# Squares of the output projection's norms summed on GpSimd with weight slots asked for ahead; seven squares summed in the down projections

## The edit

The norm of `w_out_phase` goes from `norm_square` to `norm_sum`, with the additions and the split on GpSimd instead of VectorE and an accumulator in a region that attention has done with. Six squares (kc 0 to 5) are added up there. In the down projections seven squares (kc 0 to 6) are added up instead of six, still on VectorE. The loads of the first three weight slots of the next phase are put into GpSimd's queue at the start of `w_out_phase`, ahead of its additions. The look at the next tile's x starts one weight slot earlier (5 instead of 6).

```diff
--- before.py
+++ after.py
@@ -240,6 +240,9 @@
         ATT = areg[:, 16512:20608].rearrange("p (c t) -> p c t", c=4)
         vw = areg[:, 12416:16512].bitcast(F32).rearrange("p (k t) -> p k t", k=4)
 
+        def acc_ap(s):
+            return areg[:, 16512 + s * 1024:16512 + (s + 1) * 1024].bitcast(F32)
+
         def za_off(m):
             return 20608 + m * 2048 if m < 4 else (m - 4) * 2048
 
@@ -281,6 +284,7 @@
         B_mg = [[Buf(f"mg{m}{s}") for s in range(2)] for m in range(8)]
         B_vw = [Buf(f"vw{i}") for i in range(4)]
         B_ucarry = Buf("ucarry")
+        B_acc = [Buf("acc0"), Buf("acc1")]
         B_t16 = Buf("t16")
         B_const = Buf("const")
         B_bias = Buf("bias")
@@ -342,7 +346,11 @@
 
         nslot = [0]
 
+        asked = {}
+
         def load_slot(name):
+            if name in asked:
+                return asked.pop(name)
             o, n = SLOT_OFF[name]
             i = nxt("ring", RING_SLOTS)
             nslot[0] += 1
@@ -436,7 +444,7 @@
                     done()
             put_late(qi, lag + 1, ones_mm)
 
-        def norm_sum(src, sbuf, kc, b, lag, acc, st, done=None):
+        def norm_sum(src, sbuf, kc, b, lag, acc, st, done=None, eng="dve", top=5):
             aap, abuf = acc
             if kc == 0:
                 P.op("act", (lambda e: e.activation(out=aap, in_=src, func=AF.Square)), reads=[sbuf], writes=[abuf])
@@ -457,19 +465,19 @@
                      reads=[rbuf, B_ones], writes=[B_bank[b]])
 
             def add():
-                P.op("dve", (lambda e: e.tensor_tensor(out=aap, in0=aap, in1=sqt[:, qi, :], op=ALU.add)),
+                P.op(eng, (lambda e: e.tensor_tensor(out=aap, in0=aap, in1=sqt[:, qi, :], op=ALU.add)),
                      reads=[B_sq[qi]], writes=[abuf])
 
-            if kc < 5:
+            if kc < top:
                 put_late(qi, 2, add)
-            elif kc == 5:
+            elif kc == top:
                 low = aap[:, 0:256].bitcast(BF16)
 
                 def split():
                     add()
-                    P.op("dve", (lambda e: e.tensor_copy(out=sqt[:, qi, :], in_=aap)),
+                    P.op(eng, (lambda e: e.tensor_copy(out=sqt[:, qi, :], in_=aap)),
                          reads=[abuf], writes=[B_sq[qi]])
-                    P.op("dve", (lambda e: e.tensor_tensor(out=low, in0=aap, in1=sqt[:, qi, :], op=ALU.subtract)),
+                    P.op(eng, (lambda e: e.tensor_tensor(out=low, in0=aap, in1=sqt[:, qi, :], op=ALU.subtract)),
                          reads=[B_sq[qi]], writes=[abuf])
 
                 def both():
@@ -483,7 +491,7 @@
             else:
                 def last():
                     st["both"]()
-                    if kc == 7:
+                    if kc == 7 and top == 5:
                         st["six"]()
                     ones(sqt[:, qi, :], B_sq[qi], False, kc == 7)
                     if kc == 7:
@@ -533,7 +541,7 @@
         def spread_xs(s, gcol, wait=0):
             by_two(s, lambda kc: norm_apply(xs_ap(kc, s), B_x[kc][s], hs_ap(kc, s), B_h[kc][s], kc, s, gcol), None, wait)
 
-        def fed_norm(s, lags, then, summed=True, quarters=False):
+        def fed_norm(s, lags, then, summed=True, quarters=False, eng="dve", top=6, acc=None):
             st = {}
 
             def feed(m):
@@ -541,8 +549,8 @@
                     norm_stat(NB[s], s)
                     then(s)
                 if summed:
-                    norm_sum(xs_ap(m, s), B_x[m][s], m, NB[s], lags[m == 7], (ftmp[:, 3 + s, :], B_tmp[3 + s]), st,
-                             done if m == 7 else None)
+                    norm_sum(xs_ap(m, s), B_x[m][s], m, NB[s], lags[m == 7], acc or (ftmp[:, 3 + s, :], B_tmp[3 + s]), st,
+                             done if m == 7 else None, eng, top)
                 else:
                     norm_square(xs_ap(m, s), B_x[m][s], m, NB[s], lags[m == 7], done if m == 7 else None, quarters)
             return feed
@@ -1085,6 +1093,9 @@
 
         def w_out_phase(feeds):
             slots = [load_slot(f"WO{mq}") for mq in range(2)]
+            ahead = [f"GU2_{jp}" for jp in range(RING_SLOTS - 2)]
+            got = [load_slot(name) for name in ahead]
+            asked.update(zip(ahead, got))
             for s in range(2):
                 cols = slice(s * 512, (s + 1) * 512)
                 for m in range(8):
@@ -1156,16 +1167,19 @@
             w_in_phase(mt)
             gates_phase(mt, attention(mt))
             to_h3 = lambda s: spread_xs(s, G3, 2)
-            w_out_phase([fed_norm(s, [2, 1], to_h3, False) for s in range(2)])
+            handoff(flat(flat(B_attp)), B_acc)
+            w_out_phase([fed_norm(s, [2, 1], to_h3, eng="pool", top=5, acc=(acc_ap(s), B_acc[s])) for s in range(2)])
             drain()
             handoff(mixer_bufs, flat(B_a) + B_xp)
+            acc_over = lambda: handoff(B_acc, [B_a[j][1] for j in range(10, 15)])
             if nxt_mt is not None:
                 tok = nxt_mt["tok0"]
                 load_xp(tok, "xpb")
 
                 def queue_next():
+                    acc_over()
                     side_work.extend(far_norm(xp_ap, B_xp, 0))
-                ffn_up(2, (0, 1), mid=(6, queue_next))
+                ffn_up(2, (0, 1), mid=(5, queue_next))
                 flush()
                 apply_from(xp_ap, B_xp, 0, G1)
                 load_xp(tok + 512, "xpc")
@@ -1175,7 +1189,7 @@
                                               (ftmp[:, 2, :], B_tmp[2])))
                 side_work.extend([lambda: None] * 8 + [queue_second])
             else:
-                ffn_up(2, (0, 1))
+                ffn_up(2, (0, 1), mid=(5, acc_over))
 
             def to_out(s, own0=own0, nxt_mt=nxt_mt):
                 def store(own0=own0, nxt_mt=nxt_mt):
```

## What the kernel has to compute

```python
def rmsnorm(x, g):
    return x * lax.rsqrt(jnp.mean(x * x, axis=-1, keepdims=True) + EPS) * g

def swiglu(x, w_gate, w_up, w_down):
    return (jax.nn.silu(x @ w_gate) * (x @ w_up)) @ w_down

x = x + 0.5 * swiglu(rmsnorm(x, ffn1_norm), ffn1_w_gate, ffn1_w_up, ffn1_w_down)
h = rmsnorm(x, mix_norm)
u = h @ w_in                                  # pool channels, q, k, v
y_pool = pool_mixer(u_pool, pool_w) @ w_branch_pool
y_attn = chunk_attention(q, k, v, rel_bias) @ w_branch_attn
gates = sigmoid(h @ w_gate + b_gate)          # two branches
x = x + (gates[0] * y_pool + gates[1] * y_attn) @ w_out
x = x + 0.5 * swiglu(rmsnorm(x, ffn2_norm), ffn2_w_gate, ffn2_w_up, ffn2_w_down)
return rmsnorm(x, final_norm)
```

## Where the time went without the edit

| | |
|---|---|
| time, median of 3 runs | 1511.02 us (1510.79 to 1511.25) |
| the profiled execution: its own time; span of its slowest core | 1518.19 us; 1516.6 us |
| spans of the 8 cores | 1506.4 to 1516.6 us |
| TensorE (PE) busy | 1488.8 us, 98% |
| VectorE (DVE) busy | 541.0 us, 36% |
| ScalarE (ACT) busy | 463.1 us, 31% |
| GpSimd (POOL) busy | 66.3 us, 4% |

### Profiler output for the unedited kernel

The page is one execution under the profiler, slowest core; times in us unless marked ns, Lnnn a source line. Parts: engine busy times, 40 slices in busy tenths (PEclk is TensorE's granted clock), DMA queues, the critical chain, the costliest instruction groups (busy, mean ns, idle before and its releaser), DMA issues.

```text
span 1516.6 us, 20636 instructions; the slowest of 8 cores (1506.4 to 1516.6 us)
## 1 busy us (share of the span) xinstructions
PE 1488.8 (98%) x7598; PEld 673.4 (44%) x7598; DVE 541.0 (36%) x872; ACT 463.1 (31%) x696; POOL 66.3 (4%) x129
## 2 busy tenths in 40 slices
PE   6999999999999999999999999999999999999997
PEld 2444444444444444444444444444444444444444
DVE  2313324112526554213335311124626555111124
ACT  3313112211357634113122311112358534111112
POOL 0000000000000000000000000000000000000000
PEclk9999999999999999999999999999999999999999
DMA  9863346998640454543364993344530643442333
GB/s 196 190 107 53 58 86 103 192 175 141 104 81 2 75 93 96 102 80 67 51 133 78 185 215 59 55 76 84 86 57 2 102 83 66 84 73 50 61 54 112
DMA packets 32482, 142.89 MB, mean 94 GB/s; under 512 B 2816, under 2 KB 5248, under 8 KB 21888
## 3 DMA queue, kind: packets, MB, share of 16 engines
q0 software_dynamic: 18000, 115.09, 45.5%
q1 hardware_dynamic: 14384, 26.48, 5.7%
HBM read 248.25 MB, written 8.39 MB: 169 GB/s over the span
## 4 chain that ended last, share of the span: by engine, by line
PE 94%; DMA 3%; DVE 1%; ACT 1%; issue 1%; DVEq 0%; SPq 0%; ACTq 0%; POOLq 0%
PE ps L400 80%; PE ps L388 5%; PE ps L878 4%; PE ps L965 2%; PE ps L927 2%; DMA xs<-xT 2%; DMA ring<-wst 1%; PE ps L456 1%; PE ps L433 0%; DVE hs L505 0%; DVE ftmp L460 0%; DVE xs L662 0%; ACT L499 0%; ACT ftmp L939 0%; DVE ps L935 0%
## 5 line engine op out<-in xcount | busy, mean ns | idle before, releaser
L400 PE MATMUL ps<-hs,ring 128*128 128x512 bf16 x3672 | 807.4, 381 | 0.6 <-DMA ring<-wst 0.6
L400 PEld LDWEIGHTS ps<-hs,ring 128*128 128x128 bf16 x3672 | 360.3, 98 | 437.6 <-issue 14.4
L400 PE MATMUL ps<-areg,ring 128*128 128x512 bf16 (+1 forms) x2004 | 436.2, 373 | 0.0
L585 DVE TENSOR_TENSOR areg<-ftmp,ps 128x512 bf16<-128x512 f32 x198 | 135.8, 688 | 524.0 <-PE ps L400 488.0
L400 PEld LDWEIGHTS ps<-areg,ring 128*128 128x128 bf16 x2004 | 196.0, 98 | 221.8 <-issue 3.8
L583 ACT ACTIVATE ftmp<-ps 128x512 f32<-128x512 f32 x198 | 118.2, 597 | 508.6 <-PE ps L400 495.7
L318 POOL DMA_DIRECT2D ring<-wst x125 | 66.1, 530 | 1390.6 <-PE ps L400 1165.9
L599 DVE SCALAR_TENSOR_TENSOR xs<-ps,xs 128x512 f32<-128x512 f32 x69 | 47.6, 690 | 165.8 <-PE ps L400 139.4
L445 ACT ACTIVATE sqt<-xs 128x512 bf16<-128x512 f32 x56 | 35.2, 629 | 216.8 <-DVE xs L599 216.8
L935 DVE TENSOR_TENSOR ps<-ps,biasT 128x512 f32<-128x512 f32 (+1 forms) x80 | 46.9, 588 | 87.5 <-PE ps L927 87.5
L505 DVE SCALAR_TENSOR_TENSOR hs<-xs,cvt,rtmp 128x512 bf16<-128x512 f32 x80 | 54.6, 746 | 36.2 <-ACT rtmp L501 36.2
(11 more groups left out here) (84 smaller groups left out, 622.6 us busy)
## 6 DMA issues: line engine op xcount, KB each, us to landing
ring<-wst POOLq DMA_DIRECT2D x81, 1024.0 KB, 10.3
ring<-wst POOLq DMA_DIRECT2D x40, 704.0 KB, 7.5
xs<-xT SPq DMA_DIRECT2D x3, 2048.0 KB, 25.3
outT<-xs SPq DMA_DIRECT2D x12, 512.0 KB, 24.5
areg<-xT SPq DMA_DIRECT2D x3, 1536.0 KB, 15.7
xs<-xT SPq DMA_DIRECT2D x8, 512.0 KB, 12.9
outT<-xs SPq DMA_DIRECT2D x8, 256.0 KB, 2.8
ring<-wst POOLq DMA_DIRECT2D x2, 512.0 KB, 9.6
```

The lines of the kernel that those rows point to most:

```text
L400: ins = t.matmul(out_ap, l, r, start=(i == 0), stop=(i == n - 1))
L585: P.op("dve", (lambda e, bu=bu, ti=ti, j=j: e.tensor_tensor(out=a_ap(j, s), in0=ftmp[:, ti, :], in1=bank_ap(bu), op=ALU.mult)), reads=[B_t ...
```

## On the chip

New time over old: 0.9974, so close to no change.

The changed kernel takes 1507.18 us against 1511.02 us, a ratio of 0.9974 (95% interval 0.9967 to 0.9982), or 2.7 to 5.0 us less. The forecast was 1506.5 us, faster. The page of the changed kernel, the same lines as the earlier trace rows: busy time by engine, and the chain that ended last by engine.

A forecast was written before the change was run, and what follows sets the result against it. TensorE, busy 98% of the span, was taken as the bound. Output projection 3.5 us plus down projections 1.8 us gave 5.3 us, less 0.8 us for stalls and semaphores: 1506.5 us, range 1504.3 to 1511.5.

The forecast's parts named there:

- Counting matmuls on the bounding engine: Output and down projections: each ones matmul removed from TensorE saves 0.22 us of the end, 5.3 us in sum.
- The output projection's term: Output projection, four norms: four of eight ones matmuls go from each, 16 x 0.22 = 3.5 us saved.
- has a longer group behind it: Output projection, half 1: a longer matmul group was to cover GpSimd's split, so no stall was counted there.
- the zero for what GpSimd's additions do to VectorE: Output projection: the adds replace nothing on VectorE, so they were counted as zero.
- half 0's wait: Output projection, half 0: TensorE stalls about 0.3 us in each of two tiles for GpSimd's split.
- GpSimd's length: Output projection, half 0: add, copy and subtract at twice VectorE's length, 3.6 us, against 3.4 us available.
- The other side: Output projection: GpSimd adds take 2.8 us, TensorE waits some 8 us per half 0, 6 per half 1; near 1535 us.
- The down projections' term: Down projections, eight norms: one of four ones matmuls goes in each, 8 x 0.22 = 1.8 us saved.
- Asking ahead: Weight loads requested early in GpSimd's queue: already queued in that order, so counted as zero.

## Review

### Why the forecast came out right, and where its terms were off

**The outcome.** The kernel is 3.8 us faster (1511.02 to 1507.18 us) chiefly because summing seven instead of six squares in the down projections frees TensorE of eight ones matmuls and shortens waits of the kernel before: that part alone, with the output projection left as it was, took 1507.40 us, and between fixed points of the trace it saves 2.6 us of the 3.4 us that the whole change saves there. The output projections give the other 0.85 us. The forecast had these shares the other way round, 2.7 us from the output projections and 1.8 us from the down projections.

**Counting matmuls on the bounding engine** was right. TensorE is busy 98% of the span, a ones matmul costs 0.216 us of it, and exactly 24 went (7598 to 7574): 5.2 us.

**The output projection's term was mis-sized.** It was put at 3.5 us less 0.8 us for waits. It gave 3.5 less 2.6: 0.43 us in each tile, where 1.73 us of matmuls had gone. The step that failed is the one that gave half 1 no wait because it "has a longer group behind it", with the zero for what GpSimd's additions do to VectorE. While GpSimd adds half 1's squares, VectorE multiplies half 0's x by its factor, both inputs in SBUF, and each engine holds up the other: the multiplies go from 0.74 to 1.00 us on average (1.64 at most), GpSimd's additions from 1.155 to as much as 1.62 us. VectorE is then late with x, the squares and the split follow, and TensorE waits for half 0's last multiplies (0.37 us in tile A, 0.62 us in tile B) and for half 1's low part (0.69 us in each). With the factor put in PSUM, so that the multiplies had one SBUF input, and GpSimd's work unchanged, multiplies and additions had their lengths alone, these waits went, and the output projections were 1.05 and 1.31 us shorter (1504.81 us in all). So 2.4 us of the 2.6 that are missing are the two engines holding each other up, shown by that run; the other 0.26 us are half 0's wait in tile A. The longer group was there as foreseen: in that run half 1's subtraction ended at 594.86 and TensorE asked for the low part at 596.22, 1.36 us later.

The Trainium skill, SBUF — State Buffer, "Who interferes with whom", says that a VectorE instruction with two SBUF inputs contends with a GpSimd instruction that reads SBUF, and one with a single SBUF input outside VectorE's two-port modes does not. This case agrees: 1003 ns with two inputs, 737 with one in PSUM, beside the same additions. The Trainium skill, SBUF — State Buffer, "Summary: rules for kernel authors", also says that of such two the second to issue is blocked until the first finishes. The trace agrees with that too. The addition that starts at 591.25, 0.59 us before a pair of multiplies ends at 591.84, takes 0.46 us longer than alone; the pair that starts at 592.36, 0.50 us before that addition ends at 592.86, takes 0.30 us longer than alone. So it goes in all 16 cases of the two tiles (core 4): the instruction that starts later grows by the rest of the earlier one, less 0.20 us if it is VectorE's and less 0.14 us if it is GpSimd's. Both sides grow because each is the later one in its turn.

**GpSimd's length** was near, and half 0's wait came out partly by luck. The split was put at twice VectorE's length, 3.6 us against the 3.4 us there were, a wait of 0.3 us in half 0 of each tile. The work was 1.16 + 0.61 + 1.16 = 2.93 us, 1.6 times VectorE's; gaps of 0.14 and 0.44 us inside, for which the sum had no term of its own, made it 3.5 us, and TensorE waited 0.26 us in tile A. In tile B the second gap was 0.15 us and half 0 had no wait; why the gap differs was not looked into. (The 3.4 us were read from rows of block 7 as if of block 5; block 5's group gives way at 578.33 and its square ends at 580.13, which is the same 1.8 us.) The other side, GpSimd at four times VectorE's length, did not happen: an addition is 1.15 us, 1.7 times VectorE's 0.69, and keeps up with a square every 1.73 us. The Trainium skill, GPSIMD Engine Reference, section 3.1, gives a ratio of 1.96 for a float32 addition of 2048 elements; here, at 512 elements with one bf16 input, it is 1.67.

**The down projections' term was too small**: 1.8 us for eight matmuls, 2.5 to 2.6 us measured. Part of the surplus is a wait of the kernel before: in tile A's second down projection the low part started 0.65 us after the high part, at 808.58 instead of 808.15, because VectorE's split stood behind eight multiplies for the next tile (core 0):

```profile
807.93 0.38 PE L456 MATMUL ps<-sqt,ones_bf 128*128 128x512 bf16 x1
808.58 0.38 PE L456 MATMUL ps<-ftmp,ones_bf 128*128 128x512 bf16 x1 [0.28 <-DVE ftmp L472]
```

With a seventh square in the sum TensorE asks for both parts 22 matmuls, 4.7 us, later and finds them ready (changed kernel, core 0):

```profile
812.88 0.38 PE L464 MATMUL ps<-sqt,ones_bf 128*128 128x512 bf16 x1
813.10 0.38 PE L464 MATMUL ps<-ftmp,ones_bf 128*128 128x512 bf16 x1
```

That is 0.43 us. With the traces matched matmul by matmul, the rest stands in two places: a wait of 0.23 us for VectorE in tile A's attention is gone, and TensorE's wait for a square in tile B's last quarters falls from 0.99 to 0.77 us. Both went as well where the down projections alone were changed. Why they went was not tested.

**Asking ahead costs nothing and is needed.** The forecast counted zero, since the loads were queued in that order already. With the early requests kept and the output projection's additions taken out, the two output projections took 74.25 us each, as before the change. Without the early requests they stand behind GpSimd's additions, and the kernel took 1541.14 us, TensorE waiting 17.7 and 15.6 us for its weights. So asking ahead is no gain over the kernel before, but the condition for putting additions on the engine that issues the loads.

**GpSimd or VectorE.** With the same additions on VectorE (one run, 1508.61 us) the two output projections were 1.9 us longer than with GpSimd, and 1.0 us longer than with no additions at all: VectorE has about 2.8 us of work (an addition of a square, a pair of multiplies and an addition to x, 0.69 + 1.41 + 0.69) for a group of 1.73 us while the multiplies last. The choice of GpSimd was right even with the contention.

The forecast of 1506.5 us was so close to 1507.18 us by luck, because two errors offset each other: 1.8 us too much from the output projections, 0.8 us too little from the down projections.

### What to carry to other kernels

Before work is moved to an idle GpSimd, look at what VectorE does in the same microseconds: here its instructions with two SBUF inputs and GpSimd's additions waited for each other's end, and putting one of those inputs in PSUM ended it. Price each half or stage by itself: the same additions cost 0.26 us in tile A and nothing in tile B where VectorE only read PSUM and x, and 1.06 and 1.31 us where it multiplied out of SBUF. When GpSimd also issues the loads, whatever TensorE wants next has to be in its queue ahead of the arithmetic.

### What the runs showed of the hardware

GpSimd's additions at 1.15 us left VectorE's additions of a PSUM bank to x at 0.69 us, but stretched multiplies of two SBUF tensors from 0.74 to 1.00 us on average, and were themselves stretched to as much as 1.62: of two that overlapped, the later one grew by the rest of the earlier one less 0.14 to 0.20 us. ScalarE wrote the factor into PSUM in 0.60 us, and the multiplies were no slower for reading it there: 737 ns. After TensorE's wait of 17.7 us the granted clock was 0.50 and eight matmuls took 3.36 us instead of 1.73.
